# A region of its own for the last expert's rows, and the sum of the other experts' rows moved into its products

### What is the reference?

```python
def moe_ffn(h, router_w, router_b, w_gu, b_gu, w_down, b_down):
...
    logits = (hf @ router_w + router_b).astype(jnp.float32)
    top_vals, top_idx = lax.top_k(logits, TOP_K)
    gates = jax.nn.softmax(top_vals, axis=-1)
...
    def step(acc, blk):
        rows, rgate, e = blk
        xs = hf[rows]
        gu = xs @ w_gu[e] + b_gu[e]
        gate = jnp.minimum(gu[:, :D_FF], SWIGLU_LIMIT)
        up = jnp.clip(gu[:, D_FF:], -SWIGLU_LIMIT, SWIGLU_LIMIT)
        glu = gate * jax.nn.sigmoid(SWIGLU_ALPHA * gate)
        y = ((up + 1.0) * glu) @ w_down[e] + b_down[e]
        acc = acc.at[rows].add(y.astype(jnp.float32) * rgate[:, None])
        return acc, None
...
def reference(...):
...
        x = x + jnp.concatenate([attn, pool], axis=-1) @ w_out[l]
        x = x + moe_ffn(rms_norm(x, ffn_norm_w[l]), router_w[l], router_b[l],
                        w_gate_up[l], b_gate_up[l], w_down[l], b_down[l])
    return rms_norm(x, final_norm_w)
```

### What does the change do?

`ys_dram` gets 512 rows more, and the whole of it, 10.5 MB, is set to zero early by one DMA from a zeroed 4 KB row in `gu_slot_a`; the copy of the values, which uses that place later, waits for it. The destinations of expert 31 are moved to the new rows, one for each token, and `gate_last` holds each token's gate for that expert, or zero. The rows of experts 0 to 30 are so complete when expert 30's scatters have landed (`ys_settled`): from there SyncE loads them, three tiles into `gu_slot_b` and, once expert 31's gate and up products are done, the fourth into `gu_slot_a`. VectorE adds the first two tiles inside the last expert's round, ahead of its clamp, and the other two behind the round. After the last scatter only the 2 MB of new rows are loaded and added. The index arithmetic for overfull experts moves from behind the rounds to ahead of them. The loops over experts on VectorE and GpSimd are written as 15 rounds and one more. The cases with overfull experts keep the old order; this input has none.

```diff
@@ -240,6 +242,7 @@
         rot_a = part(sh, 8448, 2, 8, ROT)
         rot_b = part(sh, 8704, 2, 8, ROT)
         sq_junk = part(slot_a, 12288, D)
+        zeros = part(slot_a, 13312, D)
 
         ps = ctx.enter_context(nc.psum_tensor("ps", [P, 8, 512], F32))
 
 
         x2_dram = nc.dram_tensor("x2_dram", [S, D], F32).ap()
         xn_dram = nc.dram_tensor("xn_dram", [S, D], F32).ap()
-        ys_dram = nc.dram_tensor("ys_dram", [TOPK * S, D], F32).ap()
+        ys_dram = nc.dram_tensor("ys_dram", [(TOPK + 1) * S, D], F32).ap()
@@ -264,7 +267,8 @@
         xn_tiles = xn_dram.rearrange("(i p) d -> i p d", p=P)
         ys_halves = ys_dram.rearrange("r (h d) -> (r h) d", h=2)
         ys_quarters = ys_dram.rearrange("r (h d) -> (r h) d", h=NB)
-        ys_tiles = ys_dram.rearrange("(k i p) d -> i p k d", i=TT, p=P)
+        ys_tiles = ys_dram[0:TOPK * S].rearrange("(k i p) d -> i p k d", i=TT, p=P)
+        last_tiles = ys_dram[TOPK * S:(TOPK + 1) * S].rearrange("(i p) d -> i p d", p=P)
         w_in_v = w_in[0].rearrange("(j p) c -> p j c", p=P)
         w_out_v = w_out[0].rearrange("(j p) c -> p j c", p=P)
         w_gu_v = w_gate_up[0].rearrange("e (j p) c -> e p j c", p=P)
@@ -387,10 +396,11 @@
         lam_taken = sem("lambda_taken")
 
 
-        ys_sb = part(slot_a, 0, TT, TOPK, D)
         x2_sb = part(slot_b, 0, TT, D)
-        fnw_sb = part(slot_b, 4096, D)
-        sq3 = part(slot_b, 5120, D)
+        ys_sb = [part(slot_b, 4096 + 4096 * i, TOPK, D) for i in range(TT - 1)] + [part(slot_a, 0, TOPK, D)]
+        last_sb = part(slot_a, 4096, TT, D)
+        fnw_sb = part(slot_a, 8192, D)
+        sq3 = part(slot_a, 9216, D)
 
         block = ctx.enter_context(nc.Block())
 
@@ -409,6 +419,9 @@
             for s in range(1, 4):
                 load_w_in(s)
             sp.dma_start(w_out_sb[:, :, :], w_out_v).then_inc(s_wout, 16)
+            sp.wait_ge(zeros_ready, 1)
+            sp.dma_start(ys_dram.rearrange("(p a) d -> p a d", p=P),
+                         zeros[:, None, :].to_broadcast([P, (TOPK + 1) * TT, D])).then_inc(ys_zeroed, 16)
 
 
 
@@ -494,7 +507,17 @@
                 dn_chunk(NE - 1, c)
             for i in range(TT):
                 sp.dma_start(x2_sb[:, i, :], x2_tiles[i]).then_inc(x2_loaded, 16)
-            sp.dma_start(fnw_sb, final_norm_w.rearrange("(a n) -> a n", a=1).to_broadcast([P, D])).then_inc(fnw_loaded, 16)
+
+            def load_sums(early):
+
+                for i in range(TT):
+                    if early and i == TT - 1:
+                        sp.wait_ge(gu_done, q_all)
+                        sp.sem_inc(slot_free, 1)
+                    for h in range(2):
+                        sp.dma_start(ys_sb[i][:, 2 * h:2 * h + 2, :],
+                                     ys_tiles[i][:, 2 * h:2 * h + 2, :]).then_inc(ys_loaded[i][h], 16)
+                sp.dma_start(fnw_sb, final_norm_w.rearrange("(a n) -> a n", a=1).to_broadcast([P, D])).then_inc(fnw_loaded, 16)
 
             q_all = blocks_before(NE)
             sp.wait_ge(extra_ready, 1)
@@ -508,12 +531,14 @@
                             gu_chunk(0, e, c, ex_loaded)
                         for c in range(4):
                             dn_chunk(e, c, ex_loaded)
-
+                sp.wait_ge(all_scattered, 1)
+                load_sums(False)
+            with sp.If(n_extra <= 0):
+                sp.wait_ge(ys_settled, 1)
+                load_sums(True)
             sp.wait_ge(all_scattered, 1)
             for i in range(TT):
-                for h in range(2):
-                    sp.dma_start(ys_sb[:, i, 2 * h:2 * h + 2, :],
-                                 ys_tiles[i][:, 2 * h:2 * h + 2, :]).then_inc(ys_loaded[i][h], 16)
+                sp.dma_start(last_sb[:, i, :], last_tiles[i]).then_inc(last_loaded[i], 16)
             for i in range(TT):
                 sp.wait_ge(out_ready, i + 1)
                 sp.dma_start(out_tiles[i], x2_sb[:, i, :]).then_inc(out_stored, 16)
@@ -551,6 +576,7 @@
                            allow_small_or_imprecise_dtypes=True).then_inc(consts, 1)
             nc.gpsimd.iota(iota_n[:, :], pattern=[[1, BLK]], base=0, channel_multiplier=0,
                            allow_small_or_imprecise_dtypes=True).then_inc(consts, 1)
+            nc.gpsimd.memset(zeros, 0.0).then_inc(zeros_ready, 1)
 
             def rstd(sums, result, exponent, width, signal):
 
@@ -664,11 +690,18 @@
                 gather(e, e + 1, pool.value_load(counts_i[0:1, e:e + 1], min_val=0, max_val=S))
             pool.wait_ge(ordinals_ready, 1)
 
+            pool.wait_ge(ys_zeroed, 16)
             for u in range(2):
                 pool.dma_start(y_rows[:, u, 0:1], half_neg[:, 0:1]).then_inc(scattered[u], 16)
-            with pool.Fori(0, NE // 2) as it:
+            def two_experts(it, last):
                 for s in range(2):
                     e = it * 2 + s
+                    if last and s:
+                        a_now = pool.value_load(counts_i[0:1, bass.ds(e + A_AT, 1)], min_val=0, max_val=NE)
+                        z_now = pool.value_load(counts_i[0:1, bass.ds(e + Z_AT, 1)], min_val=0, max_val=NE)
+                        pool.wait_ge(scattered[0], a_now * 16 + 16)
+                        pool.wait_ge(scattered[1], z_now * 16 + 16)
+                        touch(NB + 2, ys_settled)
                     u = pool.value_load(counts_i[0:1, bass.ds(e + U_AT, 1)], min_val=0, max_val=2 * NE)
                     u_next = pool.value_load(counts_i[0:1, bass.ds(e + (U_AT + 1), 1)], min_val=0, max_val=2 * NE)
                     rest = pool.value_load(counts_i[0:1, bass.ds(e + C_AT, 1)], min_val=0, max_val=1)
@@ -680,6 +713,11 @@
                         scatter(s, 1, u_next + 1)
                     with pool.If(rest > 0):
                         scatter(s, 2, u_next + 1)
+
+            with pool.Fori(0, NE // 2 - 1) as it:
+                two_experts(it, False)
+            with pool.Fori(NE // 2 - 1, NE // 2) as it:
+                two_experts(it, True)
             pool.wait_ge(extra_ready, 1)
             u_all = pool.value_load(counts_i[0:1, U_AT + NE:U_AT + NE + 1], min_val=0, max_val=2 * NE)
             a_all = pool.value_load(counts_i[0:1, A_AT + NE:A_AT + NE + 1], min_val=0, max_val=NE)
@@ -743,6 +781,7 @@
             copy_qkt(7)
             for i in range(TT):
                 act.wait_ge(v_proj, i + 1)
+                act.wait_ge(ys_zeroed, 16)
                 nc.scalar.activation(v_sb[:, i, :], ps[:, i, :], ACT.Copy).then_inc(v_ready, 1)
 
             def take_o(n):
@@ -1142,6 +1181,9 @@
             seq.settle()
             seq.tick(V.reduce_sum(dst_e, eq4b.rearrange("p i k e -> p i e k"), AX))
             seq.settle()
+            seq.tick(V.tensor_scalar(dst_e[:, :, NE - 1], mask_f[:, :, NE - 1],
+                                     float(S * TOPK - OUT_OF_ROWS + OUT_OF_TOKENS), None, ALU.mult))
+            seq.settle()
             V.tensor_copy(table[:, :, 0:NE, 2], dst_e).then_inc(table_full, 1)
             seq.tick(V.tensor_scalar(spread[:, 0].rearrange("p (r n) -> p r n", r=2),
                                      ident_h[:, None, 0:PAIR].to_broadcast([P, 2, PAIR]), 2.0, None, ALU.mult))
@@ -1192,14 +1234,59 @@
                             ALU.add).then_inc(ordinals_ready, 1)
             take_x(1)
             dve.wait_ge(ordinals_ready, 1)
+            pick = gate_pick[:, :].rearrange("p (i k) -> p i k", i=TT)
+            seq.tick(V.tensor_tensor(pick, gate4, eq4[:, :, :, NE - 1], ALU.mult))
+            seq.settle()
+            seq.tick(V.reduce_sum(gate_last[:, :], pick, AX))
...
+            V.tensor_copy(counts_i[0:1, X_AT:X_AT + 1], over_sum[0:1, NE - 1:NE]).then_inc(extra_ready, 1)
 
             def dve_load(at, most):
                 return dve.value_load(counts_i[0:1, bass.ds(at, 1)], min_val=0, max_val=most)
 
+            sums = Count(dve, summed)
+
+            def add_rows(tiles):
+
+                for i in tiles:
+                    for k in range(TOPK):
+                        if k == 0:
+                            dve.wait_ge(x2_loaded, 16 * TT)
+                        if k % 2 == 0:
+                            dve.wait_ge(ys_loaded[i][k // 2], 16)
+                        sums.tick(V.scalar_tensor_tensor(x2_sb[:, i, :], ys_sb[i][:, k, :], gate4[:, i, k:k + 1],
+                                                         x2_sb[:, i, :], ALU.mult, ALU.add))
+                        sums.settle()
+
+            dve.wait_ge(extra_ready, 1)
+            n_extra = dve.value_load(counts_i[0:1, X_AT:X_AT + 1], min_val=0, max_val=MAX_EXTRA)
             n0 = seq.n
-            per = 0
-            with dve.Fori(0, NE // 2) as it:
+
+            def two_experts(it, last):
                 seq.off = it * LOOP_DVE
+                seq.n = n0
                 for s in range(2):
                     e = it * 2 + s
                     a = dve_load(e + A_AT, NE)
@@ -1216,6 +1303,9 @@
                     dve.wait_ge(scattered[1], z * 16 + 16)
```

(111 more changed lines are left out.)

### Where does the old version spend its time?

The page is one execution under the profiler, slowest core; times in us unless marked ns, Lnnn a source line. Parts: engine busy times, 40 slices in busy tenths (PEclk is TensorE's granted clock), DMA queues, the critical chain, the costliest instruction groups (busy, mean ns, idle before and its releaser), DMA issues.

```text
span 1362.7 us, 21887 instructions
## 1 busy us (share of the span) xinstructions
PE 1181.0 (87%) x6498; PEld 442.9 (33%) x6499; DVE 356.9 (26%) x926; ACT 245.1 (18%) x412; POOL 162.6 (12%) x213
## 2 busy tenths in 40 slices
PE   7999998399889989989988799898887999999970
PEld 3444554223323323323332223232222333333320
DVE  3115622421212212212212202131111221222237
ACT  2115511011211212112112102121111111112111
POOL 1544210100000100000010000000000000000002
PEclk9999999599989989989999889998898999999995
DMA  9400193449699999999899999999999999999826
GB/s 327 145 0 8 47 418 146 155 189 361 266 408 403 413 406 406 404 417 416 348 388 415 407 414 405 403 405 400 405 417 395 409 403 408 414 410 409 349 95 274
DMA packets 90837, 453.40 MB, mean 333 GB/s; under 512 B 11003, under 2 KB 11056, under 8 KB 57946
## 3 DMA queue, kind: packets, MB, share of 16 engines
q1 hardware_dynamic: 80928, 430.47, 78.8%
q0 software_dynamic: 7200, 17.06, 3.5%
q10 hardware_dynamic: 2682, 5.54, 1.2%
HBM read 443.58 MB, written 16.38 MB: 338 GB/s over the span
## 4 chain that ended last, share of the span: by engine, by line
PE 45%; DMA 44%; DVE 5%; issue 3%; ACT 2%; SPq 0%; POOL 0%; ACTq 0%; POOLq 0%; DVEq 0%
PE ps L1588 16%; DMA gu_slot_b<-in_w_gate_up 16%; DMA gu_slot_a<-in_w_gate_up 15%; DMA dn_slot<-in_w_down 12%; PE ps L1620 8%; PE ps L1370 4%; PE ps L1455 4%; PE ps L1598 3%; PE ps L1384 2%; PE ps L1447 1%; PE ps L1633 1%; PE ps L1606 1%; DVE gu_slot_b L1321 1%; PE ps L1574 1%; DMA x_dram<-shared 1%
## 5 line engine op out<-in xcount | busy, mean ns | idle before, releaser
L1588 PE MATMUL ps<-gu_slot_a,shared 128*64 128x512 f32 x1152 | 261.4, 595 | 0.0
L1620 PE MATMUL ps<-dn_slot,shared 128*64 128x512 f32 x1024 | 250.5, 630 | 0.5 <-issue 0.3
L1588 PE MATMUL ps<-gu_slot_b,shared 128*64 128x512 f32 x896 | 210.9, 612 | 0.0
L651 POOL DMA_INDIRECT ys_dram<-shared,small x45 | 45.1, 1002 | 817.1 <-ACT shared L824 817.1
L1588 PEld LDWEIGHTS ps<-gu_slot_a,shared 128*64 128x64 f32 x1152 | 79.0, 136 | 139.5 <-issue 136.1
L1620 PEld LDWEIGHTS ps<-dn_slot,shared 128*64 128x64 f32 x1024 | 73.5, 144 | 124.0 <-issue 121.2
L817 ACT ACTIVATE shared<-shared 128x256 f32<-128x256 f32 x77 | 32.1, 417 | 452.3 <-DVE shared L1112 452.3
L1094 DVE CAST small<-ps 128x3 bf16<-128x3 f32 x34 | 5.6, 163 | 385.7 <-PE ps L1560 385.4
L1588 PEld LDWEIGHTS ps<-gu_slot_b,shared 128*64 128x64 f32 x896 | 63.7, 140 | 109.9 <-issue 107.7
L817 ACT ACT_TABLE_LOAD x45 | 57.7, 1283 | 119.8 <-issue 119.5
L1112 DVE TENSOR_SCALAR shared<-ps 128x256 f32<-128x256 f32 x77 | 32.4, 420 | 166.2 <-PE ps L1588 162.7
(11 more groups left out here) (244 smaller groups left out, 946.6 us busy)
## 6 DMA issues: line engine op xcount, KB each, us to landing
gu_slot_b<-in_w_gate_up SPq DMA_DIRECT2D x128, 1024.0 KB, 7.4
gu_slot_a<-in_w_gate_up SPq DMA_DIRECT2D x128, 1024.0 KB, 7.4
dn_slot<-in_w_down SPq DMA_DIRECT2D x128, 1024.0 KB, 7.8
gu_slot_b<-in_w_in SPq DMA_DIRECT2D x4, 2048.0 KB, 17.4
gu_slot_a<-ys_dram SPq DMA_DIRECT2D x8, 1024.0 KB, 12.3
dn_slot<-in_w_out SPq DMA_DIRECT2D x1, 4096.0 KB, 33.6
shared<-in_x SPq DMA_DIRECT2D x4, 512.0 KB, 6.5
x_dram<-shared ACTq DMA_DIRECT2D x4, 512.0 KB, 8.2
```

The lines of the kernel that those rows point to most:

```text
L651: pool.indirect_dma_start(out=ys_quarters if rest else ys_halves, out_offset=bass.IndirectOffsetOnAxis(ap=idx_dst[:, s, u:u + 1], axis=0), ...
L1588: mm = MM(two_ways(ps[PAIR * r:PAIR * r + PAIR, bank, :]), bias_sel[:, s, :] if j < 0 else xe_t[:, j, first:first + PAIR], src[:, :, at:at ...
L1620: mm = MM(out[PAIR * r:PAIR * r + PAIR, :], act_t[:, 2 * u + c, a, PAIR * w:PAIR * w + PAIR], dn_slot[:, k, 2 * SUB * r:2 * SUB * r + 2 * ...
```

### How fast was the old version?

| what | value |
|---|---|
| median of 3 runs | 1365.29 us (1362.96 to 1365.76) |
| the profiled execution, its own time | 1364.75 us |
| its span | 1362.7 us |
| PE busy | 1181.0 us (87%) |
| DVE busy | 356.9 us (26%) |
| ACT busy | 245.1 us (18%) |
| POOL busy | 162.6 us (12%) |
| mean granted TensorE clock | 0.939 of full |
| chain that ended last | PE 45%, DMA 44%, DVE 5%, issue 3%, ACT 2% |
| first load of scattered rows issued | 1324.10 us |
| copies of the values out of PSUM (ACT L746) | 4, from 89.9 to 103.1 us |
| final norm weight, 0.5 MB, issued behind x2 | 1285.90 us |

### Did it help?

About level: a run takes 0.35% less time than it did.

| | before | after |
|---|---|---|
| median of 13 runs | 1364.92 us (1362.35 to 1368.4) | 1360.48 us (1358.3 to 1363.59) |
| ratio, 95% interval | | 0.9965 (0.9953 to 0.9977) |
| span of the profiled execution | 1362.7 us | 1356.7 us |
| PE, DVE, ACT, POOL busy, us | 1181.0, 356.9, 245.1, 162.6 | 1184.4, 362.1, 245.1, 162.7 |
| written to HBM | 16.38 MB | 26.87 MB |

A forecast was written before the change was run, and what follows sets the result against it. TensorE was taken to bound the time until the last expert's scatter, then the chain load, add, normalise, store. The terms -12.5 + 7.4 + 2 = -3.1 us gave 1362 us, 8 in 10 between 1355 and 1370.

The forecast's parts named there:

- Gain behind the scatter: After the last expert's scatters only 2 MB and four adds follow: about 26 us against 38.6, gain 12.5 us.
- The late transpose: Last expert: eight adds ahead of VectorE's clamp wait for queued loads, so TensorE's transpose starts near 1312.8, 7.4 us late.
- The clock: TensorE's clock may fall in the gap ahead of the last expert's late transpose; 2 us added.
- The zeroing: The 10.5 MB write from about 51 us lands near 77 us, ahead of the copy at 89.9 that waits.
- The index arithmetic: Moved ahead of the rounds, it hides under the first expert's products; no term in the sum.
- The slower case: Half clock for all 13 us of products, zeroing at 200 GB/s holding value copies 10 us: about 1375 us; slower 0.23.

### Why the prediction held, and where its terms were off

**The main cause.** The kernel became 4.4 us faster (1364.92 to 1360.48) because the work between the last scatter and the end went from 38.6 to 22.9 us: 2 MB of loads and four adds stand there in place of 8 MB and sixteen. Of these 15.7 us, 12.7 were given back in the last expert: 8.8 because eight adds stand in VectorE's order ahead of the clamp on which TensorE waits, 1.9 because TensorE's clock fell to half in that gap, and 2.0 because the last scatter ran beside VectorE's adds. That leaves 3.0 us in the traces, measured from a product that both kernels have ahead of the last expert's transposes, just below the timed gain of 3.1 to 6.4 us; the rest of it, some 1.4 us, stays unexplained. In the four kernels of the experiments the difference of the medians and the difference of the traces from that product to the end, each against the kernel before, lie 0.2 to 1.2 us apart. The 3 us more between the two spans arose in the rounds bounded by weight loads, where the two traces drift against each other by up to 3.7 us in the other direction, and where runs with the same instructions lay 5.7 us apart; they aren't explained by the change.

The forecast was 1362 us, between 1355 and 1370, as the sum of -12.5 us behind the last scatter, +7.4 for a late transpose and +2 for TensorE's clock.

**Gain behind the scatter: forecast 12.5 us, measured 15.7.** The forecast counted about 26 us from the first load behind the last scatter to the end. The mechanism held, the size was 3 us too small. The first rows came after 3.2 us (forecast 3.6). The first tile's way from its table load to its multiply was taken over as 5.6 us from the kernel before, but took 3.5 (1338.42 to 1341.90). There GpSimd had formed the root beside VectorE's adds, in 1.27 and 1.62 us; with VectorE waiting for it, the same two operations took 0.18 and 0.57. The first two rows are of the kernel before, the others of the changed kernel:

```profile
1337.68 1.27 POOL L557 TENSOR_SCALAR small<-small 128x1 f32<-128x1 f32 x1 [13.61 <-ACT gu_slot_b L872]
1339.03 1.62 POOL L559 TENSOR_TENSOR small<-small 128x1 f32<-128x1 f32 x1
...
1338.42 1.28 ACT L911 ACT_TABLE_LOAD   x1 [10.23 <-DVE gu_slot_b L1391]
...
1340.96 0.18 POOL L583 TENSOR_SCALAR small<-small 128x1 f32<-128x1 f32 x1 [7.17 <-ACT gu_slot_a L911]
1341.23 0.57 POOL L585 TENSOR_TENSOR small<-small 128x1 f32<-128x1 f32 x1
...
1342.19 1.04 POOL L583 TENSOR_SCALAR small<-small 128x1 f32<-128x1 f32 x1 [0.40 <-ACT gu_slot_a L911]
```

The last is the same operation for the next tile, beside a VectorE multiply, at 1.04 us.

**The late transpose: forecast 7.4 us, measured 8.8.** The forecast let the last of the two tiles' rows, queued behind the down weights and x2, set the end of the eight adds, and these the clamp and TensorE's first transpose. That the rows would queue was right: VectorE sat idle 6.17 us for them, with the DMA at over 400 GB/s all the while. Then all eight adds ran without a wait (10.53 us), so VectorE and not the last MB, as forecast, set their end, 0.9 us later than forecast when counted from the common product; between them and the transpose it took 2.3 us (forecast 1.8). With all adds moved behind the last expert's round and the loads left as early, the transpose followed the products with no gap and the kernel took 1356.35 us. With one tile of adds left ahead of the clamp the gap was 3.40 us where two tiles gave 8.73, and the kernel took 1357.06 us. So the adds' place is the cause, and the early loads cost nothing.

**The clock: forecast 2 us, measured 1.9.** The forecast expected TensorE's clock to fall in the gap ahead of the late transpose. TensorE had no product from 1302.5 to 1311.24, and the granted clock was 1.00 up to 1305, 0.51 over 1305 to 1310 and 0.50 over 1310 to 1315, and the products behind the gap took 15.21 us in place of 13.28. With no gap they took 13.3 again, at a granted clock of 1.00. With one tile of adds ahead of the clamp, and so a gap of 3.40 us, they still took 14.91, at a clock of 0.92 and then 0.74: a gap less than half as long cost 1.6 us, nearly as much.

**The scatter: not in the sum, measured 2.0 us.** GpSimd's last scatter took 4.5 us from issue to landing, where the kernel before had 2.5, with VectorE adding the third and fourth tile beside it. With VectorE held until the scatter had landed, which took 2.5 us again, the products' end was again 5.39 us ahead of the first load, though the kernel as a whole took 1366.74 us, because eight adds then stood behind the scatter. So VectorE's adds are what slowed the scatter, and not its new destination; by how much they do so is not fixed, for with all sixteen adds behind the round, and running all through the scatter, only 0.3 us were lost. This is the step that the forecast lacked. It and the later transpose cancelled the larger gain, 3.4 us against 3.2: that the forecast sum of -3.1 us agrees with the traces' -3.0, although three of its terms were off, is luck.

The Trainium skill, on the page "SBUF — State Buffer", section "Who interferes with whom", states that a VectorE instruction with two inputs in SBUF contends with a GpSimd instruction that reads SBUF, through a port pair that is locked exclusively, and that the order of issue decides which of the two is blocked. The trace agrees for GpSimd's arithmetic: VectorE's multiply ran from 1341.90 to 1343.18, and GpSimd's one-column operation, begun at 1342.19, ended at 1343.23. The scatter is slowed too (1.82 and 4.5 us in place of 1.0 and 2.5), by adds that have two such inputs; whether by the same contention, no run here shows.

**The zeroing: forecast to be hidden, and it is.** It landed 53.1 us after its issue at 22.21, so at 75.3, ahead of the copies near 90 us. Alone in the kernel before it gave 1365.28 beside 1364.68 us, ratio 0.9997 (0.9984 to 1.001). The index arithmetic that moved ahead of the rounds was forecast to be hidden too. The index products at 317.64 us in the kernel before came at 317.73 to 317.80 in the three other kernels that have both this arithmetic and the zeroing, and at 319.27 in the changed kernel, so neither delays the first rounds by itself.

**The slower case.** The forecast named about 1375 us for a half clock through all 13 us of products and a write at 200 GB/s, a rate that one 512 KB store of the kernel before gives by its 2.6 us to landing. Its terms add up to more, 1365.3 - 12.5 + 7.4 + 13 + 10 = 1383 us. Neither came: the clock was back near full from 1315 (0.97 over 1315 to 1320), and the write alone ran at 415 to 427 GB/s.

### What carries over to other kernels?

Work that is moved under another stage is free only where its engine has nothing later in its queue that the limiting engine waits for, or waits for it late enough: ask what stands behind it in program order, not whether the engine is idle. Here VectorE was 26% busy and yet eight adds ahead of a clamp, 10.5 us long, delayed TensorE by 8.8 us, and the gap then cost 1.9 us of clock; the same adds behind the round left TensorE without a gap and took the kernel from 1360.48 to 1356.35 us (5.2 us less by the traces). When rows are taken over from a trace as terms of a sum, look at what ran beside them: the same GpSimd operation was 0.18 or 1.27 us.

### What did the runs show of the hardware that was not expected?

The last expert's second indirect scatter, formed by GpSimd beside VectorE's 128x1024 adds, took 4.5 us (changed kernel) and 5.1 us (one tile of adds ahead of the clamp) from issue to landing, against 2.5 us with VectorE quiet. The issue of a scatter beside such adds was 1.2 to 2.1 us long against 1.0. The delay is not a constant: with all adds behind the round, adds ran all through it too, and the end of the products was 5.7 us ahead of the first load (1316.4 to 1322.04), only 0.3 more than with VectorE quiet. What sets it within that range was not tried. TensorE's clock fell for a gap of 3.40 us between the last expert's products as well as for one of 8.73, and the products behind took 14.91 and 15.21 us in place of 13.28.
